# Where the first stage's MLP loads the next mixer's input weights

## What was changed

In stage `(0, 0)` alone, the eight `WIN` slices are no longer loaded at steps `f` = 0 to 7 of the first half. Slices 0, 1 and 2 are loaded in the first half's down-projections, after steps `d` = 1, 3 and 5, and slices 3 to 7 at steps `f` = 17 to 21 of the second half. No other stage changes, nor any byte that is loaded.

```diff
@@ -2102,7 +2102,10 @@
                     product(f - 1)
                 if f % 11 > 2:
                     next(md, None)
-                if f < 8 and nxt[0] < 4:
+                if g == (0, 0):
+                    if f > 16:
+                        load_win(e, nxt[0], nxt[1], f - 14)
+                elif f < 8 and nxt[0] < 4:
                     load_win(e, nxt[0], nxt[1], f)
                 if f == 12 and nxt[0] < 4:
                     e.wait_ge(*on("cv", ((pi, l, tiles[-1].idx), 5)))
@@ -2113,6 +2116,8 @@
             w = dnn((pi, l))
             if ti == len(passes[pi]) - 1 and hf * 8 + d + w < 16:
                 load_wd(e, pi, l, hf * 8 + d + w)
+            if (pi, l, hf, ti) == (0, 0, 0, 1) and d in (1, 3, 5):
+                load_win(e, 0, 1, d // 2)
 
         def prog_pool(e):
```

## What the kernel has to compute

```python
    mix = jnp.concatenate([y_ssd, o], axis=-1) @ w_out
    x = x + g1 * mix
    h = rms_norm(x, norm_ffn) * (1 + sc2) + sh2
    up, ffn_new = causal_dwconv(h @ w_up, ffn_prev, conv_ffn_w, conv_ffn_b)
    u, gt = jnp.split(up, 2, axis=-1)
    x = x + g2 * ((jax.nn.silu(gt) * u) @ w_down)
```

## Where the time went without the edit

| | |
|---|---|
| median of 3 runs | 3456.05 us |
| lowest and highest run | 3451.5 and 3935.11 us |
| the profiled execution's own time | 3457.76 us |
| its span on the slowest core (core 1) | 3456.2 us |
| spans of the 8 cores | 3438.5 to 3456.2 us |
| busy share of the span: TensorE, VectorE, ScalarE, GpSimd | 92%, 59%, 48%, 31% |
| TensorE's share of the chain that ended last | 76% |
| DMA's share of that chain | 4% |
| DMA queue of the GpSimd issues | 214.81 MB, 37.9% of 16 engines' span |

### Its profile

How to read it: one execution, slowest core, us unless ns; L and a number is a source line. 1 busy time by engine, 2 the same in 40 slices (tenths; PEclk the granted TensorE clock), 3 DMA queues, 4 the chain that set the end, 5 groups by cost and what they waited for, 6 DMA issues and landing times.

```text
span 3456.2 us, 57698 instructions; the slowest of 8 cores (3438.5 to 3456.2 us)
## 1 busy us (share of the span) xinstructions
PE 3175.7 (92%) x18212; PEld 1465.9 (42%) x18212; DVE 2038.6 (59%) x3613; ACT 1651.0 (48%) x2436; POOL 1081.7 (31%) x1101
## 2 busy tenths in 40 slices
PE   4799998999989999899989999899998899888999
PEld 1344444444444444444444444444444444443444
DVE  2456454576447674575645764575645768446856
ACT  2454236652466245652366434662456524465522
POOL 2243321443124340433223431333413334123322
PEclk9899999999999999999999999999999999999999
DMA  9578540374405631184413640156341553203343
GB/s 171 87 111 146 90 76 1 56 121 83 139 3 98 110 53 18 29 138 78 118 41 72 108 79 18 22 97 104 84 109 29 92 88 64 35 4 68 62 71 90
DMA packets 115328, 264.59 MB, mean 77 GB/s; under 512 B 28256, under 2 KB 35296, under 8 KB 114528
## 3 DMA queue, kind: packets, MB, share of 16 engines
q0 software_dynamic: 80048, 214.81, 37.9%
q1 hardware_dynamic: 34992, 46.09, 4.3%
HBM read 455.72 MB, written 20.84 MB: 138 GB/s over the span
## 4 chain that ended last, share of the span: by engine, by line
PE 76%; issue 6%; DVE 6%; ACT 6%; DMA 4%; POOL 1%; DVEq 0%; ACTq 0%; SPq 0%; POOLq 0%
PE pp L990 32%; PE pp L957 16%; PE pp L622 5%; PE pp L944 4%; PE pp L656 3%; PE pp L689 2%; PE pp L645 2%; PE pp L601 1%; DVE TMPN L1408 1%; DMA WDA<-wdn 1%; DMA XT<-xT 1%; ACT HTB L1123 1%; DMA WUA<-wup 1%; PE pp L669 1%; PE pp L869 1%
## 5 line engine op out<-in xcount | busy, mean ns | idle before, releaser
L990 PE MATMUL pp<-HTB,WUA 128*128 128x512 bf16 x4832 | 1073.1, 381 | 26.6 <-ACT HTB L1123 11.2
L1318 ACT ACTIVATE UN<-pp,VEC 128x1024 f32<-128x1024 f32 x352 | 424.0, 1205 | 906.2 <-PE pp L990 891.6
L990 PEld LDWEIGHTS pp<-HTB,WUA 128*128 128x128 bf16 x4832 | 469.3, 98 | 597.1 <-issue 53.5
L2091 POOL TENSOR_TENSOR UNI<-UN 128x1024 bf16<-128x1024 f32 x176 | 415.0, 2358 | 650.3 <-ACT UN L1334 409.5
L957 PE MATMUL pp<-UNI,WDA 128*128 128x512 bf16 (+1 forms) x2464 | 502.6, 365 | 32.5 <-DVE ACS L1734 17.6
L1707 DVE SCALAR_TENSOR_TENSOR UN<-pp,VEC,UN 128x1022 f32<-128x1022 f32 x352 | 450.9, 1281 | 26.6 <-DVE UN L1704 0.9
L1765 DVE SCALAR_TENSOR_TENSOR XT<-pp,MOD,XT 128x512 f32<-128x512 f32 x256 | 186.2, 748 | 385.6 <-PE pp L957 385.5
L957 PEld LDWEIGHTS pp<-UNI,WDA 128*128 128x128 bf16 x2464 | 225.9, 99 | 303.3 <-issue 53.1
L1695 DVE SCALAR_TENSOR_TENSOR UN<-pp,VEC,UN 128x1023 f32<-128x1023 f32 x176 | 225.6, 1282 | 158.6 <-ACT UN L1318 158.4
L944 PE MATMUL pp<-HTB,WINA 128*128 128x512 bf16 (+1 forms) x1152 | 239.5, 363 | 9.8 <-DVE XT L1659 5.5
L1704 DVE SCALAR_TENSOR_TENSOR UN<-pp,VEC,UN 128x1023 f32<-128x1023 f32 x176 | 225.7, 1282 | 7.3 <-DVE UN L1692 0.8
(11 more groups left out here) (365 smaller groups left out, 3936.7 us busy)
## 6 DMA issues: line engine op xcount, KB each, us to landing
WUA<-wup POOLq DMA_DIRECT2D x151, 512.0 KB, 6.5
WDA<-wdn POOLq DMA_DIRECT2D x100, 352.0 KB, 6.0
WINA<-win POOLq DMA_DIRECT2D x56, 514.0 KB, 8.1
XT<-xT SPq DMA_DIRECT2D x65, 256.0 KB, 5.9
WINA<-wout POOLq DMA_DIRECT2D x64, 256.0 KB, 8.2
yT<-XT SPq DMA_DIRECT2D x64, 256.0 KB, 4.2
SMP<-wup POOLq DMA_DIRECT2D x25, 512.0 KB, 9.4
HS<-wdn POOLq DMA_DIRECT2D x28, 352.0 KB, 5.2
```

The costliest lines, as they stand in the source:

```text
L990: mm = e.matmul(BK[two[ti]][:, :], lhsT=WU[f % wn(g)][:, k, u * 128:(u + 1) * 128], rhs=HTB[:, k, ti * 512:(ti + 1) * 512], start=k == 0, ...
L1318: e.activation(out=ACC[f % 2][u], in_=PP[two][:], func=AF.Identity, scale=VEC[:, l, col:col + 1], bias=VEC[:, l, 226 + u * 22 + f:227 + u ...
L2091: e.tensor_tensor(out=ACTT[:, f % 11, 0:1024], in0=ACC[f % 2][0], in1=ACC[f % 2][1], op=ALU.mult).then_inc(*pool("act", (g, f)))
```

## Timing with the edit

About level: a run takes 0.32% less time than it did.

| | before | after |
|---|---|---|
| median | 3454.08 us (13 runs) | 3444.32 us (13 runs) |
| lowest run | 3445.52 us | 3438.27 us |
| ratio, after to before | | 0.9968, 95% interval 0.9956 to 0.998 |
| spans of the 8 cores in the profiled execution | 3438.5 to 3456.2 us | 3415.9 to 3445.1 us |

The kernel became 11.0 us faster by these, or 0.32% by the ratio (9.8 us at the medians of all 13 runs), and the interval lies wholly under 1.

What follows compares the result with a forecast made beforehand. TensorE was taken to set the pace, with DMA holding it up in the first half's later up-projections. Gains of 9.4 us less 1 us allowed gave about 8 us, so 3448 us, range 3441 to 3456 us.

Steps and rivals of the forecast that it cites:

- the waits for w_up would go: First half's later up-projections, core 1: TensorE's five waits for w_up, 7.7 us in all, should go.
- one step's lower clock would return: First half's up-projections: one waiting step took 8.75 us at lower granted clock against 7.07; likely 1.7 us gained.
- The size of waits and clock together: First half's up-projections: 7.7 us of waits and likely 1.7 us of clock should go, 9.4 us.
- the 4.0 us wait for VectorE ahead of the down-projections would stay: Ahead of the down-projections: 4.0 us wait for VectorE's small w_ada work behind its last convolution, not for DMA; stays.
- the new places have room save at the step where three loads meet: Down-projections and second half's last up steps stay below 170 GB/s; only at step 17 three loads meet, 1 us allowed.
- later stages only shift: Stages after the changed stretch: bound by TensorE, they only shift in time.
- The sum: Whole kernel: 9.4 us less 1, about 8 us gained, 0.2% of the time.
- The other side: Freed TensorE gets less clock later, or w_up and w_down pieces land late; over 8 us return, then about 3460 us.

## Review

### Why the prediction was right, and where its sizes were off

The main cause of the result: in the fourth to eighth up step of the first stage's MLP, a piece of w_up, a piece of w_ada and a slice of WIN, 512 to 514 KB each, were asked for in a step that takes TensorE 7.31 us. The DMA engines delivered 169 GB/s, which is about 9.3 us for the three, and the w_up piece that TensorE needed next landed 17.4 us (median) after its issue, with 13 us of lead. Without the WIN slices it landed in 8.3 us, and the first half's up-projections fell from 101.73 to 90.76 us on the mean of the cores; the kernel fell by 0.32%, 11 us. Shown by the runs: with GpSimd's issues kept and only their bytes moved, these up-projections took 90.60 us; with slices 3 to 7 moved and slices 0 to 2 left, 90.60 us; with seven eighths of the bytes of the eight w_ada pieces loaded there taken out and WIN left in place, 90.76 us; with the WIN bytes dropped altogether, 90.60 us.

Core 1's window from 300 to 320 us before the change (us, busy time of TensorE, its weight loads, VectorE, ScalarE and GpSimd, granted clock, DMA share, GB/s):

```profile
300.00:320.00 20.00, 16.91 (x121) 8.28 (x118) 13.94 (x18) 8.53 (x8) 11.27 (x11) 1.00 1.03 169
```

Point by point:

- That the waits for w_up would go: right. None is left in the first half on any core.
- That one step's lower clock would return: right. Before, one or two of these later steps on each core ran in part at a lower granted clock, and their 32 products took up to 8.75 us in place of 7.07; that is 2.2 us on the mean core. After, the 32 products of each of these steps took 7.07 us.
- The size of waits and clock together, given as 9.4 us: too small. It was read from core 1 alone, and a term was missing. On the mean of the cores it was 8.1 us of listed waits, 2.2 us of clock and 0.6 us of hand-over between steps, 10.97 us in all. The hand-over: without a wait a step begins 7.31 us after the last, 0.14 us before that one's last products end, and a step that waits cannot overlap so. On core 1 the step at 302.00 us lasted 8.61 us, which is 7.31, 1.16 of wait and 0.14. Cores 0, 3, 5 and 7 had 2.6 to 5.1 us of the waits under another name, as the rows below show, and cores 3, 4 and 6 another 0.4 to 0.5 us.
- That the 4.0 us wait for VectorE ahead of the down-projections would stay: right, 3.97 us before and after.
- That the new places have room save at the step where three loads meet, for which 1 us was allowed: right at that step, and near in size. The second half's up-projections grew by 0.72 us on the mean; four of the eight cores waited for w_up there, by 0.70 to 2.25 us, and the others not at all. The down-projections of the first half had a little less room than forecast: three cores waited 1.13 to 1.43 us for w_down there, where one had waited 0.64 us before, and the mean grew by 0.20 us. Not all of that is the slices' doing, as one core waited 1.42 us there with the WIN bytes dropped.
- That later stages only shift: borne out by four variants of the kernel without these waits, which took 2928.3 to 2928.8 us from the next mixer's first product on (mean of the cores), against 2928.9 us in the kernel before. The changed kernel itself took 2923.1 us there, 5.8 us less, and no run shows why.
- The sum, given as 8 us: 10.1 us in the stretch and 11.0 us for the kernel. The mis-sized term is the first, 9.4 for 10.97.
- The other side, that TensorE running closer together would be granted less clock later and give the gain back: it did not come. The median granted clock of each die's cores was 0.975 and 0.975 before, 0.976 and 0.976 after.

TensorE's timeline on core 0 before, where part of the same wait has VectorE's name:

```profile
317.14 7.07 PE L990 MATMUL pp<-HTB,WUA 128*128 128x512 bf16 x32 [1.71 <-DMA WUA<-wup]
324.05 0.55 PE L972 MATMUL pp<-CSB,KV 128*128 128x6 bf16 x16
327.26 7.07 PE L990 MATMUL pp<-HTB,WUA 128*128 128x512 bf16 x32 [2.67 <-DVE UN L1695]
334.17 0.55 PE L972 MATMUL pp<-CSB,HS 128*128 128x6 bf16 x16
336.45 7.07 PE L990 MATMUL pp<-HTB,WUA 128*128 128x512 bf16 x32 [1.74 <-DMA WUA<-wup]
```

The step at 327.26 us waits for its weights, its PSUM banks and nothing else. The VectorE instruction named ran from 325.67 to 326.95 us and was only the last of the candidates to end. The w_up piece that this step uses was issued at 308.61 us and landed at 326.91 us, 0.35 us before the step began. The pieces of the two steps whose wait has w_up's name landed at 316.79 and 336.10 us, 0.35 us before theirs as well. In all four variants, and with the change, VectorE does the same work and this wait is gone from the first half on all cores, so it was the late w_up piece too.

The Trainium skill, "DMA: Bandwidth & Descriptors", section "Bandwidth", says that with both cores of an HBM pair streaming each gets roughly half of the bandwidth, about 358 GB/s, and that for transfers between HBM and SBUF this side binds. The trace agrees as far as it goes: with every core loading, core 1 wrote 169 GB/s of bf16 from 300 to 340 us, which at two bytes read for one written is 338 GB/s from HBM. No run here tells whether HBM or something else set that limit. By the page's figure a step's three pieces, 3.15 MB read, would take an estimated 8.8 us, more than the 7.31 us of a step as well.

What the new place costs, on core 5 after: TensorE's timeline around the step that waits, and the three w_up loads issued at 432 to 448 us.

```profile
445.44 7.07 PE L990 MATMUL pp<-HTB,WUA 128*128 128x512 bf16 x32
452.34 0.55 PE L972 MATMUL pp<-CSB,KV 128*128 128x6 bf16 x16
455.14 7.07 PE L990 MATMUL pp<-HTB,WUA 128*128 128x512 bf16 x32 [2.25 <-DMA WUA<-wup]
```

```profile
L1929 POOL DMA_DIRECT2D WUA<-wup x3: 538/548/548, 432.5 to 447.1; - x3
...
DMA to landing us min/median/max: 9.4/13.7/14.5
```

The w_up piece issued at 440.31 us, behind the last w_ada piece and a WIN slice, took 14.5 us. Its step would have begun 7.31 us after 445.44 us, which is 12.4 us after the issue. It is the same effect as before, once instead of at five steps.

### What to carry to other kernels

Add up the bytes that each step of a loop asks of the DMA engines, and divide by the step's time; a prefetch that fits on the average can still be too much in the steps where three streams meet, and there the stream with the shortest lead pays. Move the stream with the longest lead, here the next mixer's weights, to steps where another has ended; moving only the five slices that met the others gave all of the gain in the first half. At each step w_up was issued last, behind w_ada and WIN; no run here tried to issue it first. Size such a gain from all cores, since one core's waits and one execution's span (22 us shorter on core 1, of which 13 us lie in the stretch that the change touches) mislead.

### What was not expected of the hardware

A DMA busy share near 1 did not by itself mean that anything waited. In a variant that keeps a load of 64 of each WIN slice's 2056 columns at its old step and moves the rest like the change, core 1's windows were (us, busy time of TensorE, its weight loads, VectorE, ScalarE and GpSimd, granted clock, DMA share, GB/s):

```profile
300.00:320.00 20.00, 20.00 (x137) 9.72 (x135) 14.57 (x19) 9.73 (x9) 9.98 (x10) 1.00 0.98 147
320.00:340.00 20.00, 20.00 (x123) 9.52 (x121) 14.47 (x19) 9.21 (x9) 8.95 (x11) 1.00 0.97 148
```

DMA's share is 0.98 and 0.97, yet TensorE is busy for all of the 20 us; the kernel before showed 1.03 and 1.01, at 169 and 170 GB/s, with TensorE busy for 16.91 and 17.23 of 20 us. The share is of the engines' time and not of bytes: the bytes moved fell by an eighth and the share by a twentieth. The time from issue to landing told the two apart, 8.6 us against 17.4 us; the share hardly did.
